# The output projection of an encoder layer as a 2x2 block product with seven block products

### What is the reference?

```python
merged = (g[:, :, 0] * (o_a @ w_br_a[l])
          + g[:, :, 1] * (o_b @ w_br_b[l])
          + g[:, :, 2] * (o_c @ w_br_c[l]))
x = x + merged @ w_out[l]
...
h = _rmsnorm(x, norm_ffn_g[l])
gt, up = jnp.split(h @ w_gate_up[l], 2, axis=-1)
x = x + (jax.nn.silu(gt) * up) @ w_down[l]
```

### What was edited?

`merged` (A) and `w_out` (B) are cut into 2x2 blocks of 512x512, and the product is built from seven block products of 4 steps each (28 steps of 12 matmuls: 336 in all, where 16 outputs by 24 matmuls made 384). The sums of blocks that some products need are made by GpSimd: 16 sums of `w_out` rows and 3 of `merged` in `block_merge`, 13 more of `merged` at the head of `block_ffn`, each 128x512. All eight `w_out` slabs are loaded in `block_merge` (four at tile 8, one each at tiles 15 to 18). A ring of six slots holds the split operands of six steps; ScalarE and VectorE fill it (`out_high_of`, `out_low_of`), two 128x512 pieces a step. Products that share a term pile up in the same banks, and after each product VectorE adds four banks to a quarter of the residual (`take_product`). `block_merge` now does the first two steps of the first product in place of four outputs. At the end, the last two products finish token tile by token tile, and all eight feature groups are transposed after the last product.

```diff
+def out_step(nc, ps, keep, n, t):
+    p, k = divmod(n, KH)
+    a, w = keep["out"]["ring"][n % OUT_RING]
+    rows = slice(t * P, (t + 1) * P)
+    out = bank(ps, (4, 0)[p % 2] + t)
+    first, last, onto = k == 0 and p in (0, 1, 5), k == KH - 1, p in (2, 3, 4, 6)
+    nc.tensor.matmul(out, a[:, 0, rows], w[:, 0, :], start=first, stop=False, skip_group_check=onto)
+    nc.tensor.matmul(out, a[:, 0, rows], w[:, 1, :], start=False, stop=False, skip_group_check=onto)
+    return nc.tensor.matmul(out, a[:, 1, rows], w[:, 0, :], start=False, stop=last, skip_group_check=onto)
...
# block_merge, SyncE
+                    for k in range(KH):
+                        sp.dma_start(product_of["early"][:, k, :], out_w[k]).then_inc(out_loaded, 16)
+                if OUT_LATE_AT <= q < OUT_LATE_AT + KH:
+                    k = q - OUT_LATE_AT
+                    sp.dma_start(product_of["late"][:, k, :], out_w[KH + k]).then_inc(late_rows[k], 16)
...
# block_merge, GpSimd
+            for k in range(KH):
+                pool.wait_ge(late_rows[k], LATE_FROM[k] + 16)
+                out_sum(o["t1"][:, k, :], o["b12"][:, k, :], o["b11"][:, k, :], 0)
+                out_sum(o["b12"][:, k, :], o["b22"][:, k, :], o["b12"][:, k, :], 0)
+                pool.wait_ge(out_summed, 4 * k + 1)
+                out_sum(o["t2"][:, k, :], o["b22"][:, k, :], o["t1"][:, k, :], 0)
+                pool.wait_ge(out_summed, 4 * k + 3)
+                out_sum(o["t4"][:, k, :], o["b21"][:, k, :], o["t2"][:, k, :], 0)
+            for k in range(KH - 1):
+                pool.wait_ge(added, 2 * KT + 2 * (KH + k) + 2)
+                out_sum(o["s1"][:, k, :], o["a21"][:, k, :], o["a22"][:, k, :], 1)
...
# block_ffn, GpSimd
+            out_sum(o["s1"][:, KH - 1, :], o["a21"][:, KH - 1, :], o["a22"][:, KH - 1, :], 1)
+            for k in range(KH):
+                if k == KH - 1:
+                    pool.wait_ge(out_summed, S1_LAST)
+                out_sum(o["s2"][:, k, :], o["s1"][:, k, :], o["a11"][:, k, :], 0)
+            for k in range(KH):
+                pool.wait_ge(out_summed, S2_FROM + k)
+                out_sum(o["s4"][:, k, :], o["a12"][:, k, :], o["s2"][:, k, :], 0)
+            for k in range(KH):
+                out_sum(o["a21"][:, k, :], o["a11"][:, k, :], o["a21"][:, k, :], 0)
...
# block_ffn, VectorE
+            for n in range(OUT_EARLY, OUT_STEPS):
+                p, k = divmod(n - OUT_RING + 1, KH)
+                if k == 0 and p >= 1:
+                    take_product(p - 1)
+                out_low_of(n)
...
+            take_product(OUT_PRODUCTS - 2)
+            stats(0)
+            scale(0, range(4))
+            take_product(OUT_PRODUCTS - 1, range(0, 3))
+            h_low(0, range(0, 3))
+            take_product(OUT_PRODUCTS - 1, [3])
+            h_low(0, range(3, KT))
...
# block_ffn, TensorE
+            for p in range(OUT_PRODUCTS):
+                if p >= 2:
+                    pe.wait_ge(out_taken, 4 * (p - 1))
+                by_tile = range(KH - TILE_STEPS, KH) if p >= OUT_PRODUCTS - 2 else ()
+                for k in range(0 if p else OUT_EARLY, KH):
+                    if k in by_tile:
+                        continue
+                    n = KH * p + k
+                    pe.wait_ge(out_low, out_lows(n))
+                    for t in range(4):
+                        last = out_step(nc, ps, keep, n, t)
+                    last.then_inc(out_stepped, 1)
...
-            down(OUT_GROUPS - 1, a, w, range(0, 14))
-            turn(0, range(0, 4))
-            down(OUT_GROUPS - 1, a, w, [14])
-            turn(0, range(4, KT))
-            down(OUT_GROUPS - 1, a, w, [15])
+            turn(0, range(KT))
```

More of the change, by code:

```diff
@@ L1458, in block_merge @@
         out_w = w_out[0].rearrange("(k p) n -> k p n", p=P)
-        out_raw = [o_flat[:, n * D:(n + 1) * D] for n in range(2)]
+        product_of = keep["out"]
+        OUT_LATE_AT = 2 * KT - 1
         block = ctx.enter_context(nc.Block())
@@ L1904, in _ @@
                 branch(q)
[L1905 to L1925, removed]
+            pe.wait_ge(out_low, 2 * OUT_EARLY)
+            for n in range(OUT_EARLY):
+                for t in range(TT // 2):
+                    out_step(nc, ps, keep, n, t)
 def block_ffn(nc, ps, keep, scratch, merged, x_tiles, w_out, w_gate_up, w_down, final_norm_g, out):
@@ new lines, in _, with take_squares @@
+            for n in range(OUT_EARLY, OUT_STEPS):
+                out_high_of(n)
+                if n == 3 * KH:
+                    split_hi(FIRST_SLABS[0])
+                if n == 4 * KH:
+                    split_hi(FIRST_SLABS[1])
+            def take_squares(tiles):
+                for t in tiles:
+                    act.wait_ge(out_taken, 4 * (OUT_PRODUCTS - 2) + t + 1)
+                    if t == 0:
+                        act.wait_ge(out_low, out_lows(OUT_STEPS - 1))
+                    square(t, t)
@@ L2528, in _ @@
-            for group in range(OUT_GROUPS - 1):
-                n = 2 * group + 2
-                between = {3: (split_out, n), 5: (split_merged, n), 7: (split_out, n + 1), 9: (split_merged, n + 1)}
-                for o in range(OUTS):
-                    if group == 0 and o % 2 == 0:
-                        dve.wait_ge(res_loaded[o // 2], 32)
-                    add_group(group, [o])
-                    if o in between:
-                        split, number = between[o]
-                        split(number)
@@ L2811, in _ @@
         def _(pe):
-            def down(group, a, w, outputs=range(OUTS)):
-                for o in outputs:
-                    t, c = divmod(o, 2)
-                    rows, cols = slice(t * P, (t + 1) * P), slice(c * HALF, (c + 1) * HALF)
-                    if not isinstance(group, int) or group or o >= 4:
-                        pe.wait_ge(added, OUTS * group + (o - 3))
-                    for kk in range(2):
-                        last = three_passes(nc, bank(ps, 4 + o % 4), a[kk][0][:, rows], a[kk][1][:, rows],
-                                            w[kk][0][:, cols], w[kk][1][:, cols], kk == 0, kk == 1)
-                    last.then_inc(down_ready, 1)
             def tile(h):
```

250 lines of the change are left out of this document (130 added, 120 removed).

### What does the profiler show before the change?

How to read it: one execution, slowest core, us unless ns; L and a number is a source line. 1 busy time by engine, 2 the same in 40 slices (tenths; PEclk the granted TensorE clock), 3 DMA queues, 4 the chain that set the end, 5 groups by cost and what they waited for, 6 DMA issues and landing times. The chain is left out here.

```text
span 1839.1 us, 26068 instructions
## 1 busy us (share of the span) xinstructions
PE 1819.2 (99%) x9079; PEld 1532.9 (83%) x9079; DVE 1249.2 (68%) x2352; ACT 882.0 (48%) x1686; POOL 349.5 (19%) x342
## 2 busy tenths in 40 slices
PE   8999999999999999999999999999999999999998
PEld 5888888888888888888888888888888888888886
DVE  5467766566667775777645776787766777776675
ACT  5555655667666766753324212353232233344444
POOL 2356331112111111013310000002323323200011
PEclk9999999999999999999999999999999999999999
DMA  7523333122231232344336571135656576469522
GB/s 244 156 85 104 91 94 84 47 76 57 80 92 47 58 92 104 113 132 127 119 122 212 156 233 47 46 149 173 228 172 218 177 241 235 145 245 405 194 86 92
DMA packets 191161, 256.47 MB, mean 139 GB/s; under 512 B 9812, under 2 KB 132820, under 8 KB 187592
## 3 DMA queue, kind: packets, MB, share of 16 engines
q1 hardware_dynamic: 188824, 254.73, 42.2%
q10 hardware_dynamic: 2224, 0.30, 0.1%
HBM read 176.28 MB, written 71.63 MB: 135 GB/s over the span
## 5 line engine op out<-in xcount | busy, mean ns | idle before, releaser
L217 PE MATMUL ps<-h_hi,w_hi 128*128 128x512 f32 x888 | 361.1, 407 | 1.7 <-PEq L226 0.4
L219 PE MATMUL ps<-h_hi,w_lo 128*128 128x512 f32 x888 | 347.0, 391 | 0.0
L218 PE MATMUL ps<-h_lo,w_hi 128*128 128x512 f32 x888 | 346.9, 391 | 0.0
L840 POOL TENSOR_TENSOR w_lo<-w_raw,w_hi 128x256 fp32r<-128x256 f32 x148 | 108.9, 768 | 511.8 <-ACT w_hi L897 511.8
L219 PEld LDWEIGHTS ps<-h_hi,w_lo 128*128 128x128 f32 x888 | 166.7, 188 | 36.8
L217 PEld LDWEIGHTS ps<-h_hi,w_hi 128*128 128x128 f32 x888 | 167.2, 188 | 34.7 <-DVE q_stack L1036 2.0
L218 PEld LDWEIGHTS ps<-h_lo,w_hi 128*128 128x128 f32 x888 | 167.4, 188 | 29.0
L1065 DVE CUSTOM_DVE_ANT_0 probs_bc<-ps,bias 128x640 f32<-128x640 f32 (+7 forms) x128 | 90.6, 707 | 76.4 <-PE ps L1221 32.0
L2231 POOL TENSOR_TENSOR bias<-w_raw 128x512 f32<-128x512 f32 x19 | 26.5, 1397 | 527.0 <-DMA w_raw<-in_w_gate_up 527.0
L217 PE MATMUL ps<-down_ring_w,down_ring_a 128*128 128x512 f32 x308 | 119.8, 389 | 0.0
L218 PE MATMUL ps<-down_ring_w,down_ring_a 128*128 128x512 f32 x308 | 119.8, 389 | 0.0
(11 more groups left out here) (368 smaller groups left out, 4456.4 us busy)
## 6 DMA issues: line engine op xcount, KB each, us to landing
w_raw<-in_w_in SPq DMA_DIRECT2D x50, 512.0 KB, 5.1
w_raw<-in_w_gate_up SPq DMA_DIRECT2D x44, 512.0 KB, 4.1
k_stack<-k_stack SPq DMA_DIRECT2D x24, 512.0 KB, 5.4
gate_in<-gates_scratch SPq DMA_DIRECT2D x24, 512.0 KB, 3.7
down_rows<-in_w_down SPq DMA_DIRECT2D x11, 1024.0 KB, 7.2
hidden_scratch<-hidden_stage SPq DMA_DIRECT2D x22, 512.0 KB, 4.8
weight_sums_scratch<-weight_sums SPq DMA_DIRECT2D x11, 1024.0 KB, 4.9
gates_scratch<-gate_sigmoid SPq DMA_DIRECT2D x21, 512.0 KB, 3.5
```

What stands on the lines that cost most here:

```text
L217: nc.tensor.matmul(out, w_hi, x_hi, start=first, stop=False)
L218: nc.tensor.matmul(out, w_hi, x_lo, start=False, stop=False)
L219: return nc.tensor.matmul(out, w_lo, x_hi, start=False, stop=last)
L840: last = nc.gpsimd.tensor_tensor(w_lo[part], w_raw[part], w_hi[part].bitcast(F32), ALU.subtract)
```

### How fast was the old version?

| | |
|---|---|
| time, median of 3 runs | 1841.2 us (1840.81 to 1841.29) |
| profiled execution: first to last instruction (span) | 1839.1 us |
| PE busy | 1819.2 us, 99% |
| DVE busy | 1249.2 us, 68% |
| ACT busy | 882.0 us, 48% |
| POOL busy | 349.5 us, 19% |
| mean granted clock of TensorE | 0.999 of full |

### What did the forecast say?

TensorE's matmul count at its pace, plus waits, was taken as the bound. -10.9 + 9.0 + 3.4 + 3.1, less 0.1 and 0.3, made +4.2: span 1843.3, plus 2.1, 1845.4 us; 8-in-10 range 1837.5 to 1850.

### Faster or slower?

Change in run time: +0.24%.

The changed kernel took 1845.43 us (median of 11 runs, 1844.54 to 1846.78), the kernel before 1840.98 beside it. The ratio is 1.0024 (95% interval 1.0015 to 1.0032): slower by a quarter of a per cent, though 48 matmuls are gone.

What follows compares the result with a forecast made beforehand.

Steps and rivals of the forecast that it cites:

- turns of 1.70 us: Wherever GpSimd sums: each sum lets one VectorE instruction with two SBUF inputs through, 1.70 us a pair; chance 0.55.
- the same 0.4 of the forecast's sum: Small corrections to the sum: 0.1 less for a start gap, 0.3 less for small gaps taken as already counted.
- Head: Projection's start behind the barrier: low parts held by GpSimd's sums, step 8 starting at 25.3 us, +9.0 us of waits.
- The five waits of 0.68 us: Projection's start: two low parts take 3.40 us, a step's matmuls 2.72, so TensorE waits 0.68 before steps 3 to 7.
- the clock rival: Half pace after TensorE's rest at the barrier: steps 2 and 3 take 5.44 us each, swallowed by later waits; chance 0.06.
- `block_merge`: GpSimd's 16 sums in tiles 17 to 22 delay the next weights' low part: +3.1 us of TensorE waits.
- The rival that only the head pays: In `block_merge` sums fall between VectorE's instructions or the lead is longer: +1.1 us in all, 1842.3 us; chance 0.17.
- End: Projection's end: a bare chain of transposes, copies and low parts, 6.7 us from product 6 to `up`, +3.4 us.
- Matmuls and loads: 48 matmuls fewer at 0.2267 us: -10.9 us; `w_out` loads moved ahead into `block_merge` cost nothing.
- The clock at the end: At the projection's end, bare transposes let the clock fall: 12 matmuls at half pace, +2.7 us, 1848.1 us; chance 0.06.
- The rule: Shared SBUF port held for whole instructions: a pair takes 1.90 us, +8.7 us in all, 1849.9 us; chance 0.07.
- No hold: GpSimd's sums don't hold VectorE: waits of 5.4 us against 10.9 saved, -5.9 us in all, 1835.3 us; chance 0.15.

Runs made afterwards that it cites:

- e2: The changed kernel with the 13 sums behind the barrier made by VectorE, one behind each step's low parts, GpSimd resting there: 1841.55 us, ratio 0.9998.
- e10: The changed kernel with each of the 13 sums behind the barrier made by two GpSimd instructions over 256 columns: 1842.11 us, ratio 1.0004.
- e9: The changed kernel with 15 thrown-away matmuls ahead of step 2, so that TensorE doesn't rest at the barrier: 1846.20 us, ratio 1.0031.
- e3: The changed kernel without the 16 sums of `w_out` rows in `block_merge`, every load, split and matmul kept: 1842.54 us, ratio 1.0004.
- e5: The changed kernel with e4's weave mended: two ring pieces moved, ScalarE copying before it squares tiles 4 and 5: 1842.08 us, ratio 1.0006.
- e8: The changed kernel with e2, e5, e6 and e7 together: 1832.40 us (median of 5 runs), ratio to the kernel before 0.9955.
- e1: The changed kernel with GpSimd starting its 13 sums of `merged` only when VectorE has 8 low parts ready: 1842.92 us, ratio 1.0010.
- e6: e2 with nine thrown-away matmuls ahead of step 2, filling TensorE's wait at the barrier: 1838.73 us, ratio to the kernel before 0.9992.
- e7: e2 with the four last sums of `w_out` rows (`t4`) moved from `block_merge` to VectorE behind product 3's low parts: 1837.77 us, ratio 0.9981.
- e4: The changed kernel with the first half's transposes woven between and behind the last three token tiles of product 6: 1845.18 us, ratio 1.0019.

### Why was the prediction right?

The forecast was 1845.4 us by turns of 1.70 us, and 1845.43 came out by that mechanism. That the two agree to 0.1 us is partly luck: between medians taken side by side the change costs 4.45 us where 4.2 were forecast, and the kernel before took 1840.98 there, 0.2 less than the 1841.2 that the forecast started from. Between the two profiled spans it is 5.2 us, but the changed kernel's profiled execution was one of its slower ones (1846.08). By the stretches the terms add up to that: -10.9 for the matmuls, +8.9 for the head, +3.4 for the end, +3.4 for `block_merge`, less the same 0.4 of the forecast's sum, and 0.7 behind `up` that no term had.

- *Head.* Step 8 at 25.3 us behind the barrier was forecast, and 25.2 measured; the order (14 low parts, then four adds) is the one that the timeline shows. e2 and e10 show that the turns set it. The five waits of 0.68 us that were forecast stand in e9, where the clock stays at 1.00. In the changed kernel the slow clock fills the first of them, and by the starts 0.3, 0.7 and 0.7 us are left before steps 5 to 7. That half of the clock rival was right in kind, and so was its claim that the waits swallow the loss (e9); in size it was 1.7 us, not the 5.4 of two steps at half pace.
- *`block_merge`.* Forecast +3.1 us, measured 3.4 by the stretches and by the starts of the matmuls, in three waits on the weights' low part (0.8, 1.3 and 1.3 where 0.4, 1.4 and 1.4 were forecast), and 2.5 in the quickest profile of the same code; e3 takes the sums away and the loss goes. The rival that only the head pays was wrong.
- *End.* Forecast 6.7 us from product 6's end to `up`, measured 6.70 (1192.15 to 1198.85); of it e5 gives back 3.2, where the term was 3.4.
- *Matmuls and loads.* The removed matmuls are worth their 10.9 us, as e8 shows once nobody waits; the loads moved ahead cost nothing (e3).
- *The clock at the end.* The rival gave 2.7 us to a fall at `up`. It did not show in the changed kernel's profile, but in those of e1, e2, e6, e7 and e10, where the last stretch is 646.6 to 646.8 us against 645.1 to 645.5: 1.4 us, half the price.
- *The rule.* The Trainium skill, "SBUF — State Buffer", section "SBUF: two separate sides", says that the loser of the shared pair blocks for the whole instruction. The trace agrees that instructions, not bytes, are the unit (e10); a full block would make a pair 1.90 us, and it measured 1.70, so the prediction was right to take the row.
- *No hold,* 1835.3 us, was wrong as a forecast and near as a price: in e7 the turns no longer cost a wait, and its profiled execution took 1839.43 us with two falls of the clock in it, 1.5 and 1.4 us; without them that is 1836.5, an estimate.

What stays open: the 0.7 us behind `up` in the changed kernel, and why the clock fell at `up` in some profiles and not in others with the same code there. Of the 0.7 us 0.4 lie before the last matmul of the program and 0.3 behind it; neither kernel's list has a wait of TensorE behind 1200 us, and the granted clock is 1.00 from `up` to the last matmul in both.

### What carries over to other kernels?

A GpSimd elementwise operation beside a VectorE instruction with two SBUF inputs is not free work on an idle engine: each held instruction took VectorE 1.70 us instead of 0.60 here, so that a sum on GpSimd cost VectorE 1.1 us where making it would have cost 0.6, above all where TensorE has no stock. Where it must be GpSimd, place the sums where VectorE reads PSUM (its adds were not held) or rests; cutting its instructions in half spreads the loss (e10) and helps where only the first results are urgent. This block product gave up most of what its saved matmuls were worth at its two seams, so look there for what used to lie across them, and fill or weave it.

### What did the hardware show unexpectedly?

- Behind the barrier the clock fell after rests of 3.8 us (the changed kernel, e3, e4, e5) and also after shorter ones, of 2.3 us by the list in e2 and e7 and 2.8 in e10, down to 0.50 to 0.59; in e1 it stayed at 1.00 after 2.3. At `up` eight profiles have the same code, 32 transposes with no wait above 1.3 us: it fell in five of them (0.50 from 1196 to 1198 in e1) and not in the changed kernel, e3 and e9. The Trainium skill, "TensorE: Matmul & The Clock Gate", section "Why this matters for your kernels", warns of idle gaps between bursts of matmuls; the trace agrees for most of the rests at the barrier, while the falls at `up` came with no single gap above 1.3 us.
- Executions of one kernel spread with the mean granted clock: e2 from 1838.08 us (0.999) to 1843.89 (0.995). The kernel before spreads too, though its profile has no fall before the program's end: beside e1 29 of its 35 runs took 1840.1 to 1842.6 us, and six 1843.9 to 1845.0 at 0.997 or 0.998. With one profile a kernel, the runs don't tell whether a fall at `up` belongs to a kernel or to an execution. In e8 four of five lay within 0.8 us, the fifth 2.4 above the next.
